# Feeding the coefficients' two parts as one 448-wide operand in an expert layer's second sweep

**Profiler page.** How to read it: one execution, slowest core, us unless ns; L and a number is a source line. 1 busy time by engine, 2 the same in 40 slices (tenths; PEclk the granted TensorE clock), 3 DMA queues, 4 the chain that set the end, 5 groups by cost and what they waited for, 6 DMA issues and landing times. The chain is left out here.

```text
span 4572.8 us, 74330 instructions
## 1 busy us (share of the span) xinstructions
PE 4079.0 (89%) x28272; PEld 3873.6 (85%) x28272; DVE 3281.0 (72%) x5802; ACT 2027.4 (44%) x3487; POOL 1155.1 (25%) x1007
## 2 busy tenths in 40 slices
PE   6777998999999997758999999799898999989898
PEld 4655998989999996638999999699788989978897
DVE  5866799778688886456987688666586676657666
ACT  5142333667433333324544454444464454446444
POOL 0000001667687882010039645200000000000000
PEclk8888998999999998878999999899899999989999
DMA  6403345898899994305776788654324545432453
GB/s 226 146 32 131 112 149 160 308 337 294 314 328 331 334 332 165 145 11 180 252 250 211 245 297 296 201 181 164 123 74 156 189 160 182 162 115 83 152 188 125
DMA packets 281607, 896.17 MB, mean 196 GB/s; under 512 B 29424, under 2 KB 73424, under 8 KB 278822
## 3 DMA queue, kind: packets, MB, share of 16 engines
q1 hardware_dynamic: 223286, 673.80, 43.5%
q0 software_dynamic: 55520, 201.60, 13.0%
q10 hardware_dynamic: 2448, 16.02, 0.9%
HBM read 834.92 MB, written 56.14 MB: 195 GB/s over the span
## 5 line engine op out<-in xcount | busy, mean ns | idle before, releaser
L153 DVE TENSOR_TENSOR weight_lo<-weight_ring,weight_hi 128x1024 fp32r<-128x1024 f32 x1084 | 1350.7, 1246 | 696.9 <-ACT weight_hi L148 679.0
L148 ACT ACTIVATE weight_hi<-weight_ring 128x1024 fp32r<-128x1024 f32 x1084 | 1143.1, 1055 | 1396.8 <-issue 727.1
L185 PE MATMUL pair0e_acc<-pair_xh,weight_hi 128*128 128x384 f32 (+1 forms) x1152 | 409.2, 355 | 10.4 <-ACT pair0e_gelu L2331 8.5
L185 PE MATMUL pair0e_acc<-pair_xl,weight_hi 128*128 128x384 f32 (+1 forms) x1152 | 398.5, 346 | 0.0
L185 PE MATMUL pair0e_acc<-pair_xh,weight_lo 128*128 128x384 f32 (+1 forms) x1152 | 398.2, 346 | 0.0
L185 PE MATMUL pair0e_acc<-pair0e_coef_hi,weight_hi 128*128 128x384 f32 x1024 | 343.5, 335 | 9.6 <-DVE pair0e_coef_lo L2056 9.5
L185 PE MATMUL pair0e_acc<-pair0e_coef_lo,weight_hi 128*128 128x384 f32 x1024 | 342.7, 335 | 0.0
L185 PE MATMUL pair0e_acc<-pair0e_coef_hi,weight_lo 128*128 128x384 f32 x1024 | 342.6, 335 | 0.0
L185 PE MATMUL peer10e_dot<-peer_xh,weight_hi 128*128 128x224 f32 (+1 forms) x1152 | 325.0, 282 | 8.7 <-DVE weight_lo L153 6.2
L185 PE MATMUL peer10e_dot<-peer_xl,weight_hi 128*128 128x224 f32 (+1 forms) x1152 | 318.2, 276 | 0.0
L185 PE MATMUL peer10e_dot<-peer_xh,weight_lo 128*128 128x224 f32 (+1 forms) x1152 | 318.1, 276 | 0.0
(11 more groups left out here) (618 smaller groups left out, 12382.0 us busy)
## 6 DMA issues: line engine op xcount, KB each, us to landing
weight_ring<-in_w_tiles SPq DMA_DIRECT2D x572, 512.0 KB
weight_ring<-in_peer_tiles SPq DMA_DIRECT2D x512, 512.0 KB
pair_acts<-pair0e_gelu SPq DMA_DIRECT2D x64, 384.0 KB
pair0e_act_in<-pair_acts SPq DMA_DIRECT2D x64, 384.0 KB
peer_acts<-peer10e_gelu SPq DMA_DIRECT2D x64, 224.0 KB
peer10e_act_in<-peer_acts SPq DMA_DIRECT2D x64, 224.0 KB
pair_coefs<-pair0e_G ACTq DMA_DIRECT2D x12, 1024.0 KB, 12.9
pair0e_kept_in<-pair_coefs SPq DMA_DIRECT2D x64, 192.0 KB
```

Of the source, the lines that this page charges most:

```text
L148: act.activation(self.tile_of(self.hi, g), self.ring[:, g % RING, :], ACT.Copy).then_inc(self.hi_done, 2)
L153: dve.tensor_tensor(self.tile_of(self.lo, g), self.ring[:, g % RING, :], self.tile_of(self.hi, g).bitcast(F32), ALU.subtract).then_inc(sel ...
L185: last = pe.matmul(out, lhsT, rhs, start=start and i == 0, stop=stop and i == len(passes) - 1, **more)
```

**Timings so far.**

| what | value |
|---|---|
| time, median of 3 | 4571.71 us (4571.67 to 4571.98) |
| the profiled execution | 4574.64 us, span 4572.8 us |
| mean granted TensorE clock | 0.944 of full speed |
| busy: TensorE, VectorE, ScalarE, GpSimd | 89%, 72%, 44%, 25% of the span |
| the second sweep's matmuls | 3072 of 128 x 224, first at 2579.0 us, last at 2926.3 us |
| TensorE's idle time ahead of them | 4.1 us, once, for the first `coef_lo` |
| GpSimd's `weight` waiting for activations from DRAM, in the sweep | 131.0 us in 54 waits |
| ScalarE's `coef_hi` waiting for TensorE, in the sweep | 140.1 us in 108 waits |

**Task.**

```python
# one PEER layer, for tokens x (256 x 1024); 16384 experts, 8 heads, 16 chosen per head
q = x @ w_q                          # 8 heads x two halves
s1, s2 = q1 @ keys1.T, q2 @ keys2.T  # 128 + 128 scores per head
idx, score = top16 of s1[i] + s2[j]  # expert i * 128 + j
g = softmax(score)
y = sum over chosen e of  g[e] * gelu(x . u[e]) * v[e]
h = h + gate * y
```

**Change tried.** In the second sweep `coef_hi` and `coef_lo` become two halves of one buffer, `coefs`. For each output group TensorE multiplies `weight_hi` by both halves in one 448-wide matmul, and `weight_lo` by the first half in a 224-wide one: two matmuls and two weight loads in place of three. The two halves of the result lie side by side in PSUM, one bank of 512 for each of the eight groups, so that the accumulator takes all of PSUM. `dot` and `product` become views of its last four banks, and the second half of step 0 waits until the first sweep has been read out of them. The sparse tokens' result goes to the 32 columns behind each group. At the end VectorE adds both halves to `h`, in 16 operations in place of 8, with a wait between the two eights. The last of the dense coefficients are spread six half-steps earlier in the first sweep. Three activation tiles are in flight in place of two. `xt`, the turned tokens of the sparse part, moves into a half of `h` that isn't in use at that time.

```diff
--- before.py
+++ after.py
@@ -1141,6 +1141,7 @@
 GROUP = 4
 QT = 2 * PH
 ACTS_IN = 2
+ONE_ACTS = 3
 SPARSE = 32
 DENSE = T - SPARSE
 COPIES = P // SPARSE
@@ -1150,7 +1151,7 @@
 LEAD = 5
 
 
-def peer_experts(nc, W, name, layer, x, route, h, gate, const, keys_dram, acts_dram, u_rows, v_rows, x_hi, x_lo, x_at):
+def peer_experts(nc, W, name, layer, x, route, h, gate, const, keys_dram, acts_dram, u_rows, v_rows, x_hi, x_lo, x_at, spare):
 
 
     q0, u0, v0 = (W.take("peer_%s%d" % (kind, layer)) for kind in "quv")
@@ -1200,21 +1201,19 @@
         second = S.sb("second", [P, HOTS, GROUP, P])
         spread_end = spread_at[0] + 4 * 2 * HOTS * GROUP * P
         weight = over(spread_at, spread_end, "weight", [P, 2, DENSE])
-        coef_hi = over(spread_at, spread_end, "coef_hi", [P, 2, DENSE], F32R)
-        coef_lo = over(spread_at, spread_end, "coef_lo", [P, 2, DENSE], F32R)
+        coefs = over(spread_at, spread_end, "coefs", [P, 2, 2, DENSE], F32R)
         gelu = S.sb("gelu", [P, 2, 2, DENSE])
-        act_in = S.sb("act_in", [P, ACTS_IN, 2, DENSE])
+        act_in = S.sb("act_in", [P, ONE_ACTS, 2, DENSE])
         pick = S.sb("pick", [P, 3, NG])
         rows = S.sb("rows", [P, ROWS, D])
-        xt = S.sb("xt", [P, D])
+        xt = spare
         dots = S.sb("dots", [P, NG])
         share = S.sb("share", [P, NG])
         fold = S.sb("fold", [P, SPARSE])
         rows_sum = over([x_at], x_at + 4 * KD * T, "rows_sum", [P, D])[:, :]
-        acc = S.ps("acc", [P, KD, T])
-        flat = acc[:, :, :].rearrange("p k t -> p (k t)")
-        dot = S.ps("dot", [P, 2, 512])
-        product = S.ps("product", [P, 2, 512])
+        acc = S.ps("acc", [P, KD, 512])
+        flat = acc[:, 0:4, :].rearrange("p k t -> p (k t)")
+        dot, product = acc[:, 4:6, :], acc[:, 6:8, :]
         (keys_in, read_out, scored, scores_out, ordered, exp_in, exped, chosen_done, turned, routed, first_done,
          second_done, multiplied, spread_out, weighed, hi_done, weighted, twice_done, x_turned, xt_done, picked_done,
          pick_in, consumed, dotted, shared, folded) = (
...
@@ -1238,7 +1237,7 @@
             return row_step(NG - 1)
 
         def spread_step(g):
-            return routed_at[1] + 8 + g * (2 * front - 6 - routed_at[1] - 8) // groups
+            return routed_at[1] + 8 + g * (2 * front - 12 - routed_at[1] - 8) // groups
 
         @block.vector
         def _(dve):
@@ -1407,7 +1406,8 @@
                 if i == 0:
                     dve.wait_ge(xt_done, 1)
                 if i < NG:
-                    dve.tensor_tensor_reduce(here, here, xt[:, :], 1.0, 0.0, ALU.mult, ALU.add,
+                    four = here.rearrange("p (a t) -> p a t", a=4)
+                    dve.tensor_tensor_reduce(four, four, xt, 1.0, 0.0, ALU.mult, ALU.add,
                                              dots[:, j:j + 1]).then_inc(consumed, 1)
                     return
                 dve.wait_ge(consumed, i)
@@ -1447,7 +1447,7 @@
 
             def coef(j):
                 dve.wait_ge(hi_done, j + 1)
-                dve.tensor_tensor(coef_lo[:, j % 2, :], weight[:, j % 2, :], coef_hi[:, j % 2, :].bitcast(F32),
+                dve.tensor_tensor(coefs[:, j % 2, 1, :], weight[:, j % 2, :], coefs[:, j % 2, 0, :].bitcast(F32),
                                   ALU.subtract).then_inc(weighted, 1)
 
             coef(0)
@@ -1460,12 +1460,15 @@
             assert done_rows[0] == 2 * NG
             dve.wait_ge(dotted, 2)
             for n in range(KD):
-                dve.scalar_tensor_tensor(out=h[:, n, 0:SPARSE], in0=dot[:, 0, n * SPARSE:(n + 1) * SPARSE], scalar=gate(n),
+                dve.scalar_tensor_tensor(out=h[:, n, 0:SPARSE], in0=acc[:, n, 2 * DENSE:2 * DENSE + SPARSE], scalar=gate(n),
                                          in1=h[:, n, 0:SPARSE], op0=ALU.mult, op1=ALU.add)
             dve.wait_ge(W.used, 2 * (v0 + NKEYS))
-            for n in range(KD):
-                dve.scalar_tensor_tensor(out=h[:, n, SPARSE:T], in0=acc[:, n, 0:DENSE], scalar=gate(n),
-                                         in1=h[:, n, SPARSE:T], op0=ALU.mult, op1=ALU.add)
+            for half in range(2):
+                for n in range(KD):
+                    last = dve.scalar_tensor_tensor(out=h[:, n, SPARSE:T], in0=acc[:, n, half * DENSE:(half + 1) * DENSE],
+                                                    scalar=gate(n), in1=h[:, n, SPARSE:T], op0=ALU.mult, op1=ALU.add)
+                if half == 0:
+                    chain(last)
 
         spread_steps = {}
         for g in range(groups):
@@ -1480,10 +1483,10 @@
                                ).then_inc(stored[k % 2], 16)
 
             def fetch(k):
-                slot = k % ACTS_IN
+                slot = k % ONE_ACTS
                 sync.wait_ge(stored[k % 2], 16 * (k // 2 + 1))
-                if k >= ACTS_IN:
-                    sync.wait_ge(weighed, 2 * (k - ACTS_IN) + 2)
+                if k >= ONE_ACTS:
+                    sync.wait_ge(weighed, 2 * (k - ONE_ACTS) + 2)
                 sync.dma_start(act_in[:, slot, :, :].rearrange("p a t -> p (a t)"), acts_dram[k * P:(k + 1) * P, :]
                                ).then_inc(act_arrived[slot], 16)
 
@@ -1494,13 +1497,13 @@
                 if k >= 0 and k % 2 == 0:
                     store(k // 2)
                 if n == front - 4:
-                    for k in range(ACTS_IN - 1):
+                    for k in range(ONE_ACTS - 1):
                         fetch(k)
             for k in (NKEYS // 2 - 2, NKEYS // 2 - 1):
                 store(k)
             for j in range(NKEYS):
-                if j % 2 == 0 and j // 2 + ACTS_IN - 1 < NKEYS // 2:
-                    fetch(j // 2 + ACTS_IN - 1)
+                if j % 2 == 0 and j // 2 + ONE_ACTS - 1 < NKEYS // 2:
+                    fetch(j // 2 + ONE_ACTS - 1)
                 W.feed(sync, v0 + j, 1)
 
         @block.gpsimd
@@ -1525,13 +1528,13 @@
                 last.then_inc(first_done, 1)
 
             def weigh(j):
-                slot = (j // 2) % ACTS_IN
+                slot = (j // 2) % ONE_ACTS
                 if j == 0:
                     pool.wait_ge(spread_out, groups)
                 if j >= 2:
                     pool.wait_ge(weighted, j - 1)
                 if j % 2 == 0:
-                    pool.wait_ge(act_arrived[slot], 16 * (j // 2 // ACTS_IN + 1))
+                    pool.wait_ge(act_arrived[slot], 16 * (j // 2 // ONE_ACTS + 1))
                 pool.tensor_tensor(weight[:, j % 2, :], act_in[:, slot, j % 2, :], G[:, j, :], ALU.mult).then_inc(weighed, 1)
 
             pool.wait_ge(picked_done, 1)
@@ -1620,27 +1623,31 @@
                 for half in range(2):
                     part = 2 * (v0 + j) + half
                     W.wait(pe, part)
+                    if j == 0 and half == 1:
+                        pe.wait_ge(read_out, front)
+                        pe.wait_ge(spread_out, groups)
                     for i in range(4):
                         n = 4 * half + i
-                        last = run_passes(pe, acc[:, n, 0:DENSE],
-                                          W.stationary(part, i * P, (coef_hi[:, j % 2, :], coef_lo[:, j % 2, :])),
-                                          j == 0 and n % 2 == 0, j == NKEYS - 1, skip_group_check=True)
+                        w_hi, w_lo = (w[:, part % PARTS, i * P:(i + 1) * P] for w in (W.hi, W.lo))
+                        pe.matmul(acc[:, n, 0:2 * DENSE], w_hi, coefs[:, j % 2, :, :].rearrange("p a t -> p (a t)"),
+                                  start=j == 0, stop=False, skip_group_check=True)
+                        last = pe.matmul(acc[:, n, 0:DENSE], w_lo, coefs[:, j % 2, 0, :], start=False,
+                                         stop=j == NKEYS - 1, skip_group_check=True)
                     last.then_inc(W.used, 1)
                 if j == NKEYS - 2:
                     pe.wait_ge(consumed, 2 * NG)
                     pe.wait_ge(folded, 1)
-                    pe.wait_ge(read_out, front)
                     for n in range(KD):
-                        last = pe.matmul(dot[:, 0, n * SPARSE:(n + 1) * SPARSE], rows_sum[:, n * P:(n + 1) * P], fold[:, :],
-                                         start=True, stop=True)
+                        last = pe.matmul(acc[:, n, 2 * DENSE:2 * DENSE + SPARSE], rows_sum[:, n * P:(n + 1) * P], fold[:, :],
+                                         start=False, stop=False, skip_group_check=True)
                     last.then_inc(dotted, 1)
 
         @block.scalar
         def _(act):
             act.wait_ge(x_turned, 1)
             for half in range(2):
-                cols = slice(half * 512, half * 512 + 512)
-                last = act.activation(xt[:, cols], flat[:, D + half * 512:D + half * 512 + 512], ACT.Copy)
+                last = act.activation(xt[:, 2 * half:2 * half + 2, :],
+                                      flat[:, D + half * 512:D + half * 512 + 512].rearrange("p (a t) -> p a t", a=2), ACT.Copy)
```

(10 more changed lines are left out.)

**Outcome.** The kernel needs nearly the same time, 0.23% less.

The changed kernel takes 4561.1 us (median of 12 runs, 4554.49 to 4574.56), the kernel before 4571.84 us (median of 12, 4564.82 to 4578.25). The ratio is 0.9977, with a 95% interval of 0.9967 to 0.9987: faster by 10.5 us by the ratio, between 6 and 15 (the two medians are 10.7 us apart). The profiled executions are 20.1 us apart (spans 4572.8 and 4552.7 us), but 6.6 us of that lie before the changed layer begins: its first matmul of the first sweep starts at 2105.97 us before and at 2099.37 us after.

A forecast was written before the change was run, and what follows sets the result against it. The prediction took TensorE to bound the second sweep: 19 to 26 us saved there, against about 3.1 us at the end, made 16 to 23 us less. It gave 4551 us, between 4545 and 4563 us, chance of faster 0.87.

The forecast's parts named there:

- The price of a group: Second sweep, TensorE: a group takes 308 to 316 ns in place of 334.2, 19 to 26 us less over 1024 groups.
- The end: Behind the second sweep: eight more additions to h, 0.37 us each, and a wait between the halves, about 3.1 us more.
- The pace of DMA and VectorE: Second sweep: DMA must move 322 GB/s, VectorE needs 2.19 us of a step of about 2.5 us; small stalls at most.
- the forecast's other side: Second sweep: weights or coefficients come too late, 2.70 us a step, sweep 2.5 us longer, kernel 4577 us; chance of slower 0.04.
- moves work only: First sweep: spreading the last dense coefficients earlier only moves work; no time was put in the sum for it.
- the third activation tile doesn't reach TensorE: Second sweep: the third activation buffer removes only waits of GpSimd that don't reach TensorE; no time in the sum.

**Why the time lay in the range, and two steps were wrong.**

The main cause of the measured 10.5 us less is the dropped matmul and weight load of each of 1024 groups, less what the earlier spreading and the longer end take back; the third activation tile is needed for about half of it. In the traces the second sweep is 21.3 us shorter, the first sweep 5.1 us longer and the end 3.0 us longer, 13.2 us less in all. With three 224-wide matmuls put back into the changed kernel, and nothing else, the second sweep was 346.1 us again and the kernel took 1.0023 of the time of before. With only the third activation tile taken out of the changed kernel the sweep was 336.0 us.

That the time lay in the range was in part luck. The sum of the forecast was 16 to 23 us less; the measured 10.5 us, between 6 and 15, lie outside it. The stated range reached up to 4563 us, 7 us above the slower end of the sum, and the sum has no term for those 7 us.

**The price of a group was right.** The forecast took 18 ns of fixed cost from the pitch of 224-wide matmuls (111.4 ns for 93.3 ns of columns) and 12.7 ns from 384-wide ones, and gave a group 308 to 316 ns in place of 334. It is 312.5 ns in windows without a disturbance, 384 matmuls in 60 us at a granted clock of 1.00, which is 2.4 GHz, and 314.8 ns on average over 280 us. 280 ns of that are columns. Over the sweep the forecast was 19 to 26 us (18.5 to 26.7 unrounded), the trace shows 21.3; about 0.7 us of it is a shorter stretch at the lower clock at its start, not the change. The Trainium skill ("TensorE: Matmul & The Clock Gate", Back-to-back issue gap) says that the spacing in a stream of weight loads and matmuls is set by both operations. By that rule dropping a load along with a matmul is a gain although no column goes, and this trace agrees: 20.0 ns a group on average, 21.7 in windows without a disturbance.

**The end was right.** Eight more additions and a wait were forecast at 3.1 us; from the last matmul to the next stage it is 3.0 us more, 16 additions in 5.94 us.

**The pace of DMA and VectorE was right.** 322 GB/s were forecast, 304 to 319 are moved. VectorE was forecast at 2.19 us a step and is busy for 2.15 us (239 of 280 us, at 2.52 us a step). Behind the 4.1 us at the sweep's start, which were there before, TensorE's weight loads wait 1.3 us in all for coefficients. (In the forecast's other side, 2.70 us a step are 3.4 us more than 128 steps of 2.674 us, not 2.5; nothing else rests on it.)

**Wrong: that the earlier spreading "moves work only".** The forecast put it at nothing. It costs the layer 4.6 us in the changed kernel and 6.0 us in the kernel before. The spreading is TensorE's part in making the dense coefficients, beside the first sweep: it multiplies one-hots, of which GpSimd makes two of each four `first` and VectorE the rest. GpSimd was busy for 179 of 196 us in that stretch already before; its 112 one-hots took 158.5 us and its gathers 24.2 us. Asked to finish six half-steps earlier, it could not keep up: its one-hots took 172.4 us and its gathers 21.2 us, 193.6 us together, and the spreading matmuls took 192.7 us where they had taken 194.1. A half-step of the sweep is 12 matmuls, so six of them are 8.0 us at 111.4 ns. That work now stood behind the last spreading matmul (21.8 us in place of 13.8), and the stretch that it had left became only 1.4 us shorter, because TensorE waited there for one-hots. The difference, 6.6 us, is to 0.1 us what the stretch from the second routing (the last copy of the chosen experts into `route`) to the second sweep grew by: 215.5 to 222.0 us. The waits on record for GpSimd's one-hots grew by less, from 4.8 us in 5 to 8.4 us in 17; recorded matmuls overlap, so short waits can be hidden in them. With the spreading's end put back the stretch was 215.1 us and the kernel took 0.9955 of before; the same shift made in the kernel before cost it 0.19% (0.07 to 0.31). With one one-hot of four on GpSimd in place of two, the first sweep was 11.9 us shorter than in the change, 466.2 us, and the kernel took 0.9938 of before. TensorE then didn't wait for one-hots at all. So GpSimd is the limit there, and was already in the kernel before.

Why a one-hot takes GpSimd so long is only partly shown. The shortest took 780 ns, the mean was 1422 ns before and 1546 ns after, with VectorE at work beside it. The mean goes with the early spreading and not with the other parts of the change: it was 1537 ns in the kernel before with the early spreading alone, and 1438 ns in the changed kernel with the late one. The Trainium skill ("SBUF — State Buffer", SBUF: two separate sides) says that a GpSimd operation that reads SBUF and a VectorE operation with two SBUF inputs lock each other out of a shared pair of ports for a whole instruction. The one-hots read SBUF, VectorE's `weight_lo` and its products of the gathered rows have two inputs there, and a mean of 1546 ns over a shortest of 780 ns fits that rule; no run here took them away from beside the one-hots.

**Wrong: that the third activation tile doesn't reach TensorE.** With three matmuls a group this holds: with two tiles GpSimd waited 131.0 us for activations and TensorE had no gap, and with the third tile and the rest of the change in place the sweep took 346.1 us against 347.1. With two matmuls a group it doesn't hold. With two tiles the changed kernel's second sweep took 336.0 us in place of 325.8, and the kernel took 1.0002 of before (0.9989 to 1.0015). GpSimd waited 116.4 us for activations there, and TensorE's weight loads 11.9 us for coefficients. A tile lands 5.3 us (median) after its issue and feeds two steps; at the old pace with two tiles, in the kernel before with the early spreading, it was 4.9 us. Two steps take 2 x 8 x 334.2 ns = 5.35 us at the old pace and 2 x 8 x 312.5 ns = 5.0 us at the new one. So a tile that is issued one tile ahead lands within two steps at the old pace and later than that at the new. That this is what decides is worked out from these figures and not shown: no run changed the time to landing alone, GpSimd waits at either pace, and between its wait and TensorE's lies VectorE's fixed order of work.

The forecast had a way to the other side in which coefficients come too late at the new pace. That is what happens without the third tile; but it named VectorE and DMA's rate as the causes, not the time that one activation tile takes to land. The layer with two tiles is 12.6 us longer than with three, 10.2 us of it in the second sweep; 2.5 us lie in the first sweep and aren't explained. This step cost the forecast nothing, as the change has the third tile; a change without it would have gained nothing (1.0002 of before).

The forecast of 4551 us was 10 us low. 4.6 to 6.0 us of that are the spreading, the term that the sum lacked. The rest lies within the interval of the measurement, 6 to 15 us less than before, and isn't explained further.

**What to carry to other kernels.**

When a wait of an engine off the path is found harmless, ask at which pace. With two activation tiles GpSimd waited 131 us at 5.35 us for two steps, and TensorE lost nothing; with the matmuls joined, two steps being 5.0 us, it waited 116 us, and the sweep was 10 us longer than with three tiles. Before work is moved earlier, see whether the engine that makes it has room in that very stretch; read the busy time of each engine there, not over the span, where GpSimd showed 25% and in the stretch 91%. And where columns are all useful work, count instructions: joining two operands that share their stationary side saved 20 ns for each matmul and load that went.

**What was not expected of the hardware.**

The fixed cost of a matmul with its weight load at 2.4 GHz was 18 ns at 224 columns and 12.7 ns at 384. A pair of 448 and 224 columns had 32.5 ns together. How that divides isn't shown; if the 224-wide one keeps its 18 ns, the 448-wide one has 14 ns, an estimate, and more than the 12.7 ns at 384. So the cost isn't one constant, no run here shows a rule for it by width, and it doesn't vanish.

Equal executions differ more than the stages do. The same kernel's times lie up to 20 us apart (4554.49 to 4574.56), while three traces with the same early spreading gave 478.1, 478.5 and 477.8 us for the first sweep, and a fourth 480.6. With differences of 5 us, stages of a trace decided sooner than times.
